# A second mixer with its products one block later and its value quarters regrouped

## The chip, the cores and the metric

One core of a Trainium2 chip runs the whole program. The metric is the time of one execution on the device, in microseconds; the time before is the median of three runs. TensorE does the matrix products, ScalarE (ACT) the activations and the copies out of PSUM, VectorE (DVE) the scans and elementwise products, GpSimd (POOL) splits weights, and SyncE (SP) issues most DMAs.

## The reference, cut to what matters

The program is one inference step of a two-layer decoder over 1024 prompt tokens and 32 sample tokens (8 sequences of 4). The second layer is a cross-decoder layer with stick-breaking attention over shared keys and values; the prompt attends to itself, each sample sequence also to 1024 cached positions, which lie in 8 pages of 128.

```python
z = jnp.einsum('bqhd,bkhd->bhqk', q, k) * (SB_HEAD_DIM ** -0.5) + bias
mask = k_pos[None, :] < q_pos[:, None]
log1mb = jnp.where(mask, jax.nn.log_sigmoid(-z), 0.0)
log_w = jnp.where(mask, z + lax.cumsum(log1mb, axis=3, reverse=True), -jnp.inf)
return jnp.einsum('bhqk,bkhd->bqhd', jnp.exp(log_w), v)
```

Sixteen heads of 64 features are worked in eight pairs. A mixing layer is followed by an output projection and an MLP, and all of them before and behind this mixer are untouched by the change.

## The kernel before, in words

`mixer_b` (L1348) is the second mixer. A **pair** of heads goes through eight **slots**, one for each tile of 128 queries (the largest tile first, `TILE_AT`), so slot 8p + n is slot n of pair p. Every engine has its own order, written out by hand, and they meet at semaphores.

TensorE's order is made by `turns` (L1711), called once for each slot. It issues five kinds of work:

- `z` (L1582): the scores of the slot's tile for both heads, into banks 3 and 4. A tile with more than 512 keys (slots 0 to 3) has upper scores at the slot's start and lower scores behind the second block. Scores wait until ScalarE has taken the earlier ones out of these banks (`gates`, L1761).
- `turn` (L1600): one **block** of transposes into bank 5 or 6, by turns. So a block waits until ScalarE has read the block two back (`turn_read`). What is turned is listed by `turns_of` (L1391): "values" and "keys" rows of the next use, "new" sample scores, a "page" of cached keys, a "pack" (a **group** of attention weights of the slot before, up to two key blocks for two heads), "sat" (sample weights) and "ys" (sample outputs).
- `follow` (L1658): the product that uses a block once ScalarE has copied it to SBUF. For a group of weights it is the product with the value rows (L1688, bank 7); for the fourth page of a half it is the sample scores of four pages (L1673, bank 2). Other blocks have none. Before the change the product of a block follows the next block (and a third, where one is placed), and the last product closes the slot.
- `third` (L1563): one third of a projection tile (queries, keys or values of the next pair), 27 of them to a pair, spread by `THIRDS_AT`. The last pair has none.
- `values` (L1692): a **quarter** of the sample's value product: two pages of each of four sequences with the turned sample weights. Four quarters make one of two sample groups of a pair, in slots 1 and 5 (`VALUES_AT`). The fourth one adds the new rows (L1707).

ScalarE's loop (L1853) takes the blocks in the same order (`read_turn`) and puts between them the `gates` of the slot's scores (two activations for a head and half), `gates_sample` (two activations on the sample scores, behind the fourth page's block) and `rows_sample` (the copy of the sample's value product, at the end of slots 1 and 5). Its copy of a group goes into one of two tiles, and waits for the product two groups back:

```python
                    if no >= 2:
                        act.wait_ge(pv_ready, no - 1)
                    act.copy(aT[no % 2][:, 0:width], bank[:, 0:width]).then_inc(turn_read, 1)
```

VectorE (L1878) scans the gates and multiplies the weights (`chain_of`), and takes the finished tile out of bank 7 (`run_out`, L1936) before the next tile's first product.

Pages come by SyncE through a ring of eight buffers (`load_page`, L1509): load l waits until load l - 8 is used. A group's sixteen value loads need four buffers a quarter, so the third quarter's loads wait for the first quarter's product and the fourth quarter's for the second; the first key loads behind them wait for the third and the fourth quarter.

Of the kernel before, what the change touches and what calls it, by code (L numbers as in the profile page):

```python
# [43 lines left out]
SG, ROWS = 4, 32  # L44
# [1303 lines left out]
def mixer_b(nc, m, own):  # L1348
# [8 lines left out]
    PAIRS = HB // 2  # L1357
    GROUPS = [(0, 4), (4, 4), (8, 1)]
    SLOTS, RING = NC, 8
# [11 lines left out]
    PACK_AFTER, ROWS_AT = 1, {0: "values", 5: "keys"}  # L1371
    KEYS_AT, NEW_AT = {-2: (0, 0), -1: (0, 1), 2: (1, 0), 3: (1, 1)}, {-2: 0, 2: 1}
    QUERIES_AT, LATER_AT, SUMS_AT, SAT_AT, VALUES_AT, YS_AT = {-3: 0}, {-1: 0, 3: 1}, {0: 0, 4: 1}, {0: 0, 4: 1}, {1: 0, 5: 1}, {2: 0, 6: 1}
    VALUES_AFTER = {0: [0], 1: [1], 3: [2]}
    WEIGHTS_AT, STORES_AT = {0: 4, 1: 5, 4: 6}, {2: "values", 6: "keys"}
    THIRDS_AT = [4, 2, 2, 2, 4, 4, 4, 5]
    THIRDS = [(0, 3), (3, 6), (6, 8)]
# [4 lines left out]
    def at(table, s, default=None):  # L1382

        out = []
        for back in (-1, 0, 1):
            p, n = s // SLOTS - back, s % SLOTS + back * SLOTS
            if 0 <= p < PAIRS and n in table:
                out.append((p, table[n]))
        return out
# [21 lines left out]
    with ExitStack() as c:  # L1411
# [150 lines left out]
        def _(pe):  # L1562
# [19 lines left out]
            def z(p, n, x):  # L1582
                c0, c1 = CHUNKS[n][x]
                tile, u = TILE_AT[n], unit_no(p, n, x, 0)
                if n == 0 and x == 0:

                    pe.wait_ge(w.tile_free[0], p * TILES + 2 * NT)
                if u:

                    pe.wait_ge(gates_ready, u)  # L1590
                for h2 in range(2):
                    last = pe.matmul(m.bank[3 + h2][:, 0:c1 - c0], q[p % 2][hr(h2), tile * P:(tile + 1) * P], k[p % 2][hr(h2), c0:c1],
                                     start=True, stop=True, skip_group_check=True)
                if x == 0:
                    for h2 in range(2):
                        last = pe.matmul(m.bank[3 + h2][:, c1 - c0 - P:c1 - c0], m.identb[:, :], m.strict[:, :], start=False,
                                         stop=True, skip_group_check=True)
                last.then_inc(z_ready, 1)
# [93 lines left out]
            def values(p, g, quarter):  # L1692
# [12 lines left out]
                if quarter == QUARTERS - 1:  # L1705
# [2 lines left out]
                                         stop=True, skip_group_check=True)  # L1708
                    last.then_inc(pvs_done, 1)

            def turns(slot, fill, d):  # L1711

                p, n = divmod(slot, SLOTS)
                quarters = [(q, g, x) for q, g in at(VALUES_AT, slot) for x in range(QUARTERS)]
                tiles = 0 <= p < PAIRS
                lower = tiles and len(CHUNKS[n]) > 1
                if tiles:
                    z(p, n, 0)
                before = None
                for i, y in enumerate(turns_of(slot)):  # L1720
                    turn(y)
                    if fill:
                        third(p, d)
                        d, fill = d + 1, fill - 1
                    if i == 1 and lower:
                        z(p, n, 1)
                    if before is not None:
                        follow(before)
                    before = y
                    for x in VALUES_AFTER.get(i, ()):  # L1730
                        if x < len(quarters):
                            values(*quarters[x])
                while fill:
                    third(p, d)
                    d, fill = d + 1, fill - 1
                if before is not None:
                    follow(before)
                if len(turns_of(slot)) < 2 and lower:
                    z(p, n, 1)
                placed = sum(len(x) for i, x in VALUES_AFTER.items() if i < len(turns_of(slot)))  # L1740
                for y in quarters[placed:]:
                    values(*y)
# [17 lines left out]
        def _(act):  # L1760
# [92 lines left out]
            for slot in range(EARLY, LAST):  # L1853
                p, n = divmod(slot, SLOTS)
                turns = turns_of(slot)
                tiles = 0 <= p < PAIRS
                lower = tiles and len(CHUNKS[n]) > 1
                due = [(x, h2) for x in range(len(CHUNKS[n])) for h2 in range(2)] if tiles else []
                if due:
                    gates(p, n, *due.pop(0))  # L1860
                for i, y in enumerate(turns):
                    read_turn(y)
                    if due and (due[0][0] == 0 or i):
                        gates(p, n, *due.pop(0))
                    if i and turns[i - 1][0] == "page" and turns[i - 1][2][2] == SG - 1:
                        gates_sample(turns[i - 1][1], *turns[i - 1][2][:2])
                if slot == EARLY:
                    act.wait_ge(landed, 48)
                    act.wait_ge(chain, 2)
                if turns and turns[-1][0] == "page" and turns[-1][2][2] == SG - 1:  # L1870
                    gates_sample(turns[-1][1], *turns[-1][2][:2])
                for x, h2 in due:
                    gates(p, n, x, h2)
                for q, g in at(VALUES_AT, slot):
                    rows_sample(q, g)

        @block.vector
        def _(dve):  # L1878
# [399 lines left out]
```

## Time and profile before

| | us |
|---|---|
| median of three runs | 2983.94 |
| the three runs | 2983.94, 2984.82, 2976.22 |
| the profiled execution | 2977.9 |
| its span | 2976.1 |

The mean granted clock of TensorE over the span is 0.986 of full speed. The second mixer's slots lie between 1365 and 2110 us of the span: pair 0 from 1363.8, pair 2 from 1556.0, pair 7 from 2034.1. In the rows below a line of the timeline gives the start, the length, the engine, the source line, the operation with its tiles and count, and in brackets how long the engine was idle before and what ended that.

### The profile page before, as it was taken

The page shows a single profiled execution, that of the slowest core. Times are in us where ns is not written, and L with a number is a line of the kernel's source. Part 1 is how long each engine was busy: PE and PEld are TensorE (multiplying, and loading weights), DVE is VectorE, ACT ScalarE, POOL GpSimd, SP SyncE. Part 2 cuts the span into 40 slices and gives each one's busy share as a digit, 9 for nine tenths or more (in the row PEclk, how much of TensorE's full clock was granted, in tenths as well). Part 3 has the DMA queues.
Part 4 walks back from the last instruction along what each step waited for, and adds up shares of the span by engine and source line. Part 5 has one row for each costly group of instructions (what it writes and reads, how often), then busy time and mean ns, then how long its engine had stood idle before and what let it go on. Part 6 is the DMA issues. An engine that isn't in the chain of part 4 may idle for free. (4 is left out here: it accounts for less than half of the span.)

```text
span 2976.1 us, 49009 instructions
## 1 busy us (share of the span) xinstructions
PE 2847.8 (96%) x19713; PEld 2609.5 (88%) x19713; DVE 1303.7 (44%) x1851; ACT 819.4 (28%) x1675; POOL 731.6 (25%) x449
## 2 busy tenths in 40 slices
PE   7999998999999999999999999998899999999998
PEld 6988887999999999986777677665799999999997
DVE  6323345433333333355556655565543333333334
ACT  5221123201110011125555655556320111001112
POOL 3222102223232232322112111210222323223231
PEclk9999998999999999999999999999899999999999
DMA  5575524222323223234343443434311111111112
GB/s 164 187 148 187 100 30 102 92 86 86 98 85 99 85 89 94 86 103 120 113 121 107 115 128 108 121 101 114 123 50 43 44 49 42 49 42 47 45 43 79
DMA packets 361448, 277.23 MB, mean 93 GB/s; under 512 B 31379, under 2 KB 352915, under 8 KB 359251
## 3 DMA queue, kind: packets, MB, share of 16 engines
q1 hardware_dynamic: 340074, 261.97, 30.3%
q10 hardware_dynamic: 21224, 13.15, 2.3%
q8 instruction: 108, 1.77, 0.3%
q14 instruction: 42, 0.34, 0.0%
HBM read 251.06 MB, written 91.11 MB: 115 GB/s over the span
## 5 line engine op out<-in xcount | busy, mean ns | idle before, releaser
L162 POOL CAST w_hi<-w_raw 128x1024 fp32r<-128x1024 f32 x193 | 206.2, 1068 | 1606.8 <-PE bank L214 904.6
L212 PE MATMUL bank<-p_u_hi,w_hi 128*128 128x352 f32 x1536 | 496.6, 323 | 7.2 <-DVE p_u_lo L2166 5.8
L212 PE MATMUL bank<-x_hi,w_hi 128*128 128x352 f32 x1536 | 496.0, 323 | 1.7 <-PEq L2256 1.7
L213 PE MATMUL bank<-p_u_lo,w_hi 128*128 128x352 f32 x1536 | 495.7, 323 | 0.0
L214 PE MATMUL bank<-p_u_hi,w_lo 128*128 128x352 f32 x1536 | 495.5, 323 | 0.0
L214 PE MATMUL bank<-x_hi,w_lo 128*128 128x352 f32 x1536 | 493.8, 321 | 0.0
L213 PE MATMUL bank<-x_lo,w_hi 128*128 128x352 f32 x1536 | 493.2, 321 | 0.0
L164 POOL TENSOR_TENSOR w_lo<-w_raw,w_hi 128x1024 fp32r<-128x1024 f32 x193 | 468.2, 2426 | 15.5
L2116 ACT ACTIVATE p_u_hi<-p_relu 128x352 fp32r<-128x352 f32 x192 | 95.7, 499 | 1207.0 <-DVE p_relu L2163 1207.0
L2172 DVE TENSOR_TENSOR h<-bank,h 128x352 f32<-128x352 f32 x384 | 198.6, 522 | 467.1 <-PE bank L214 467.1
L2166 DVE TENSOR_TENSOR p_u_lo<-p_relu_sq,p_u_hi 128x352 fp32r<-128x352 f32 x192 | 229.1, 1193 | 182.7 <-ACT p_relu_sq L2117 182.7
L212 PEld LDWEIGHTS bank<-p_u_hi,w_hi 128*128 128x128 f32 x1536 | 288.4, 188 | 12.2 <-issue 10.0
L212 PEld LDWEIGHTS bank<-x_hi,w_hi 128*128 128x128 f32 x1536 | 288.5, 188 | 3.6 <-issue 3.6
L213 PEld LDWEIGHTS bank<-x_lo,w_hi 128*128 128x128 f32 x1536 | 289.3, 188 | 0.0
L214 PEld LDWEIGHTS bank<-x_hi,w_lo 128*128 128x128 f32 x1536 | 288.6, 188 | 0.0
L213 PEld LDWEIGHTS bank<-p_u_lo,w_hi 128*128 128x128 f32 x1536 | 288.5, 188 | 0.0
L214 PEld LDWEIGHTS bank<-p_u_hi,w_lo 128*128 128x128 f32 x1536 | 288.5, 188 | 0.0
L1915 DVE TENSOR_TENSOR_SCAN square<-square,zero 128x512 f32<-128x512 f32 (+5 forms) x192 | 217.9, 1149 | 150.5 <-ACT square L1775 149.1
L2163 DVE SCALAR_TENSOR_TENSOR p_relu<-bank,rms_inverse 128x352 f32<-128x352 f32 x192 | 100.0, 521 | 270.9 <-PE bank L214 263.5
L812 PE MATMUL bank<-x_hi,w_hi 128*128 128x352 f32 x576 | 200.7, 348 | 5.3 <-DVE p_v_next L1155 2.5
L814 PE MATMUL bank<-x_hi,w_lo 128*128 128x352 f32 x576 | 186.3, 323 | 0.0
L813 PE MATMUL bank<-x_lo,w_hi 128*128 128x352 f32 x576 | 186.1, 323 | 0.0
(271 smaller groups left out, 4426.6 us busy)
## 6 DMA issues: line engine op xcount, KB each, us to landing
k_pages<-in_cache_k SPq DMA_DIRECT2D x64, 512.0 KB, 5.9
w_raw<-in_w_up SPq DMA_DIRECT2D x64, 512.0 KB, 4.0
v_pages<-in_cache_v SPq DMA_DIRECT2D x64, 512.0 KB, 4.7
w_raw<-in_w_down SPq DMA_DIRECT2D x64, 512.0 KB, 3.4
p_pages<-k_pages SPq DMA_DIRECT2D x256, 128.0 KB, 2.4
p_pages<-v_pages SPq DMA_DIRECT2D x256, 128.0 KB, 2.4
w_raw<-in_w_in_a SPq DMA_DIRECT2D x25, 512.0 KB, 4.1
h_spill<-h SPq DMA_DIRECT2D x16, 528.0 KB, 5.2
```

The costliest lines, as they stand in the source:

```text
L162: pool.tensor_copy(m.whi[slot][:, :], m.wraw[slot][:, :]).then_inc(w.hi, 1)
L164: pool.tensor_tensor(m.wlo[slot][:, :], m.wraw[slot][:, :], f32(m.whi[slot][:, :]), ALU.subtract)\
L212: pe.matmul(bank[:, 0:TW], wh, xh, start=(k == 0), stop=False)
L213: pe.matmul(bank[:, 0:TW], wh, xl, start=False, stop=False)
L214: last = pe.matmul(bank[:, 0:TW], wl, xh, start=False, stop=(k == nk - 1))
L812: pe.matmul(bank[:, 0:TW], wh, xh, start=(kk == 0), stop=False)
L813: pe.matmul(bank[:, 0:TW], wh, xl, start=False, stop=False)
L814: last = pe.matmul(bank[:, 0:TW], wl, xh, start=False, stop=(kk == KT - 1))
L1915: dve.tensor_tensor_scan(stick, stick, m.zero[:, 0:1].broadcast_to([P, hi - lo]), sticks[h2][:, hi:hi + 1] if x else 1.0, ALU.mult, ALU.ad ...
L2163: dve.scalar_tensor_tensor(out=relu[t][:, :], in0=m.bank[t][:, 0:TW], scalar=0.0, in1=m.rs[:, toks], op0=ALU.max, op1=ALU.mult).then_inc(w ...
L2166: dve.tensor_tensor(ulo[:, u, toks], sqr[t][:, :], f32(uhi[:, u, toks]), ALU.subtract)\
L2172: dve.tensor_tensor(ht, m.bank[t][:, 0:TW], ht, ALU.add).then_inc(w.tile_free[t], 1)
```

## The change

Products: `pending` holds the blocks whose product is not yet issued. A block is turned, and directly behind it comes the product of the block two back (`settle(1)`); before any third. At the end of a slot one block stays pending, and its product is issued in the next slot, behind that tile's first scores (`settle(0)`). Only the slots before the first tile, and the last ones, settle everything.

Value quarters: in slots 1 and 5 the second quarter stands directly behind the first, the third stays behind the fourth block, and the fourth moves to the next slot (2 or 6), behind its second block and lower scores. ScalarE's copy of the sample's product moves with it, from the end of slots 1 and 5 to behind the third block of slots 2 and 6 (behind the second one where the third is "ys"), and the sample gates move one block later.

For slot 1 of a middle pair (B block, P product, T third, V quarter, Z scores), TensorE's order before and after, with the start of slot 2:

```
before: Z B0 T V1 B1 T Z' P0 V2 B2 P1 B3 P2 V3 P3 V4 | Z new T page0 T Z' B0 page1 P0 B1 page2 P1 ...
after:  Z B0 T V1 V2 B1 T Z' B2 P0 B3 P1 V3 P2 | Z P3 new T page0 T Z' V4 B0 page1 B1 P0 page2 B2 P1 ...
```

```diff
--- before.py
+++ after.py
@@ -1371,7 +1371,8 @@
     PACK_AFTER, ROWS_AT = 1, {0: "values", 5: "keys"}
     KEYS_AT, NEW_AT = {-2: (0, 0), -1: (0, 1), 2: (1, 0), 3: (1, 1)}, {-2: 0, 2: 1}
     QUERIES_AT, LATER_AT, SUMS_AT, SAT_AT, VALUES_AT, YS_AT = {-3: 0}, {-1: 0, 3: 1}, {0: 0, 4: 1}, {0: 0, 4: 1}, {1: 0, 5: 1}, {2: 0, 6: 1}
-    VALUES_AFTER = {0: [0], 1: [1], 3: [2]}
+    VALUES_AFTER = {0: [0, 1], 3: [2]}
+    LAST_VALUES_AT, LAST_AFTER = {2: 0, 6: 1}, 1
     WEIGHTS_AT, STORES_AT = {0: 4, 1: 5, 4: 6}, {2: "values", 6: "keys"}
     THIRDS_AT = [4, 2, 2, 2, 4, 4, 4, 5]
     THIRDS = [(0, 3), (3, 6), (6, 8)]
@@ -1708,35 +1709,44 @@
                                          stop=True, skip_group_check=True)
                     last.then_inc(pvs_done, 1)
 
+            pending = []
+
+            def settle(left):
+
+                while len(pending) > left:
+                    follow(pending.pop(0))
+
             def turns(slot, fill, d):
 
                 p, n = divmod(slot, SLOTS)
-                quarters = [(q, g, x) for q, g in at(VALUES_AT, slot) for x in range(QUARTERS)]
+                quarters = [(q, g, x) for q, g in at(VALUES_AT, slot) for x in range(QUARTERS - 1)]
                 tiles = 0 <= p < PAIRS
                 lower = tiles and len(CHUNKS[n]) > 1
                 if tiles:
                     z(p, n, 0)
-                before = None
+                settle(0)
                 for i, y in enumerate(turns_of(slot)):
                     turn(y)
+                    settle(1)
+                    pending.append(y)
                     if fill:
                         third(p, d)
                         d, fill = d + 1, fill - 1
                     if i == 1 and lower:
                         z(p, n, 1)
-                    if before is not None:
-                        follow(before)
-                    before = y
                     for x in VALUES_AFTER.get(i, ()):
                         if x < len(quarters):
                             values(*quarters[x])
+                    if i == LAST_AFTER:
+                        for q, g in at(LAST_VALUES_AT, slot):
+                            values(q, g, QUARTERS - 1)
                 while fill:
                     third(p, d)
                     d, fill = d + 1, fill - 1
-                if before is not None:
-                    follow(before)
+                settle(1 if 0 <= slot < SLOTS * PAIRS - 1 else 0)
                 if len(turns_of(slot)) < 2 and lower:
                     z(p, n, 1)
+                assert len(turns_of(slot)) > LAST_AFTER or not at(LAST_VALUES_AT, slot)
                 placed = sum(len(x) for i, x in VALUES_AFTER.items() if i < len(turns_of(slot)))
                 for y in quarters[placed:]:
                     values(*y)
@@ -1862,17 +1872,19 @@
                     read_turn(y)
                     if due and (due[0][0] == 0 or i):
                         gates(p, n, *due.pop(0))
-                    if i and turns[i - 1][0] == "page" and turns[i - 1][2][2] == SG - 1:
-                        gates_sample(turns[i - 1][1], *turns[i - 1][2][:2])
+                    if i == LAST_AFTER + 1 - (turns[LAST_AFTER + 1:][:1] in [[("ys", q, g)] for q, g in at(LAST_VALUES_AT, slot)]):
+                        for q, g in at(LAST_VALUES_AT, slot):
+                            rows_sample(q, g)
+                    if i >= 2 and turns[i - 2][0] == "page" and turns[i - 2][2][2] == SG - 1:
+                        gates_sample(turns[i - 2][1], *turns[i - 2][2][:2])
                 if slot == EARLY:
                     act.wait_ge(landed, 48)
                     act.wait_ge(chain, 2)
-                if turns and turns[-1][0] == "page" and turns[-1][2][2] == SG - 1:
-                    gates_sample(turns[-1][1], *turns[-1][2][:2])
+                for y in turns[-2:]:
+                    if y[0] == "page" and y[2][2] == SG - 1:
+                        gates_sample(y[1], *y[2][:2])
                 for x, h2 in due:
                     gates(p, n, x, h2)
-                for q, g in at(VALUES_AT, slot):
-                    rows_sample(q, g)
 
         @block.vector
         def _(dve):
```

## Rows read from the trace of the kernel before

**Rows 1.** The page's first part: busy time, share of the span, instructions.
```profile
PE 2847.8 (96%) x19713; PEld 2609.5 (88%) x19713; DVE 1303.7 (44%) x1851; ACT 819.4 (28%) x1675; POOL 731.6 (25%) x449
```

**Rows 2.** Busy time by stretch: length, engines' busy time, clock, DMA share, GB/s.
```profile
1556.00:1651.00 95.00, 90.67 (x796) 68.20 (x792) 55.98 (x76) 54.17 (x114) 16.49 (x9) 1.00 0.41 117
...
2034.00:2109.00 75.00, 56.19 (x523) 32.73 (x519) 48.52 (x64) 47.12 (x102) 7.12 (x4) 0.89 0.35 101
...
2034.00:2046.00 12.00, 8.86 (x40) 4.46 (x38) 11.13 (x14) 8.63 (x17) 0.00 (x0) 0.69 0.03 10
```

**Rows 3.** Waits of TensorE, 1365 to 2110: total us, times, longest.
```profile
PE bank L1688 <- ACT p_weights_t L1827: 23.5, 45, 1.0
PE bank L1702 <- DMA p_pages<-v_pages: 8.8, 9, 2.3
PE bank L1623 <- ACT p_page_keys_t L1811: 4.9, 8, 0.6
...
PE bank L1673 <- ACT p_page_keys_t L1811: 4.0, 7, 0.6
```

**Rows 4.** Timeline of TensorE: slot 1 of pair 1, then of pair 2.
```profile
1481.18 0.64 PE L1702 MATMUL bank<-p_pages,p_weights_sample_t 128*32 128x128 f32 x16 [1.36 <-DMA p_pages<-v_pages]
...
1576.73 0.66 PE L1688 MATMUL bank<-p_weights_t,p_v_rows 128*64 128x128 f32 x8
1577.85 0.64 PE L1702 MATMUL bank<-p_pages,p_weights_sample_t 128*32 128x128 f32 x16 [0.46 <-DMA p_pages<-v_pages]
1578.42 0.42 PE L1707 MATMUL bank<-p_v_rows,p_weights_sample_t 32*32 32x128 f32 x8
```

**Rows 5.** Timeline of SyncE's queue: the fourth quarter's loads, pair 2.
```profile
1573.89 1.91 SPq L1521 DMA_DIRECT2D p_pages<-v_pages  x4
```

**Rows 6.** Timeline of TensorE: slot 2 of pair 2.
```profile
1583.37 1.13 PE L1592 MATMUL bank<-p_k,p_q 64*128 64x512 f32 x4
1584.43 0.44 PE L1642 MATMUL bank<-identity,p_weights 128*128 128x128 f32 x2
...
1586.12 0.44 PE L1688 MATMUL bank<-p_weights_t,p_v_rows 128*64 128x128 f32 x4 [0.82 <-ACT p_weights_t L1827]
...
1587.77 0.66 PE L1623 MATMUL bank<-identity,p_pages 128*128 128x128 f32 x4 [0.62 <-ACT p_page_keys_t L1811]
...
1590.27 0.66 PE L1688 MATMUL bank<-p_weights_t,p_v_rows 128*64 128x128 f32 x8 [0.24 <-ACT p_weights_t L1827]
```

**Rows 7.** Timeline of ScalarE: slot 2 of pair 2.
```profile
1584.55 0.69 ACT L1774 ACTIVATE p_weights<-bank,p_bias 128x512 f32<-128x512 f32 x1 [1.94 <-PE bank L1592]
...
1585.70 0.37 ACT L1827 COPY p_weights_t<-bank 128x256 f32<-128x256 f32 x1
...
1587.10 0.61 ACT L1811 COPY p_page_keys_t<-bank 128x512 f32<-128x512 f32 x1
```

**Rows 8.** Timeline of TensorE: slot 3, then slot 6 of pair 2.
```profile
1601.82 0.66 PE L1688 MATMUL bank<-p_weights_t,p_v_rows 128*64 128x128 f32 x8 [0.98 <-ACT p_weights_t L1827]
...
1637.49 0.66 PE L1688 MATMUL bank<-p_weights_t,p_v_rows 128*64 128x128 f32 x8 [0.24 <-ACT p_weights_t L1827]
...
1639.41 1.06 PE L1673 MATMUL bank<-p_page_keys_t,p_q_sample 128*32 128x512 f32 x8 [0.57 <-ACT p_page_keys_t L1811]
```

**Rows 9.** Timeline of TensorE: scores in slot 0 of pair 2, then pair 7.
```profile
1555.98 1.13 PE L1592 MATMUL bank<-p_k,p_q 64*128 64x512 f32 x4
...
1561.04 1.13 PE L1592 MATMUL bank<-p_k,p_q 64*128 64x512 f32 x4
...
2038.46 2.01 PE L1592 MATMUL bank<-p_k,p_q 64*128 64x512 f32 x4 [2.12 <-ACT square L1775]
```

**Rows 10.** Timeline of ScalarE: slot 0 of pair 7.
```profile
2034.25 0.69 ACT L1782 ACTIVATE p_weights_sample<-bank,p_bias_sample 128x512 f32<-128x512 f32 x1 [1.41 <-PE bank L1673]
...
2037.70 0.71 ACT L1775 ACTIVATE square<-bank,p_minus_bias 128x512 f32<-128x512 f32 x1
```

**Rows 11.** Timeline of TensorE: slot 4 of pair 7.
```profile
2083.37 0.44 PE L1688 MATMUL bank<-p_weights_t,p_v_rows 128*64 128x128 f32 x4 [0.95 <-ACT p_weights_t L1827]
```

## The prediction

> **What bounds the kernel now.** I read the page's first part, then the busy time by pair of heads, then TensorE's waits inside the second mixer, and last the timelines of TensorE, ScalarE and SyncE in one middle pair (pair 2) and the last one (pair 7). TensorE is busy 96% of the span [rows 1], so only what shortens its queue, or closes an idle gap in it, counts. The change touches the second mixer's slots alone, 1365 to 2110. A middle pair lasts 95 us with 90.7 busy; the last pair, which has no projection thirds between its blocks, 75 us with 56.2 busy [rows 2]. The gaps have names [rows 3]: products wait 23.5 us for the copy of their transposed weights, value quarters 8.8 for pages, page blocks 4.9 and the sample score product 4.0 for copies of page keys. Together 41.2 us, 5.2 for each of the eight pairs. That is the prize. Below I count from start to start of the blocks in pair 2, which makes each wait some 0.05 longer than the idle shown.
>
> **Slot 1: the fourth value quarter.** It starts at 1577.85 after 0.46 of idle for its pages [rows 4]; start to start, the product before it takes 1.12 where such a product takes 0.59, a wait of 0.53. Its four loads were issued from 1573.89, when the second quarter released their buffers [rows 5]: 3.96 us from release to use. After the change the second quarter stands directly behind the first, about 3.2 us earlier, and the fourth comes in slot 2, so the wait goes: 0.53. In pairs 1, 3 and 5 the same wait is longer, 1.36 of idle in pair 1 [rows 4]; I take 0.9 more for each of the three, 2.7 in all. Next to be late there is the third quarter: its four loads need the same 3.96 from the first quarter's release, and its place comes some 5.5 later. Covered.
>
> **Slot 2: the copies.** Count from the lower scores at 1583.37. Now they hold TensorE 1.06, the first group's product waits to 1586.12, the third page block to 1587.77, and a later product 0.24 [rows 6]: 0.84 + 0.78 + 0.25 = 1.87 start to start. What ends last is ScalarE's queue: gates from 1.18 (1584.55), the first copy at 2.33, gates again, the second page's copy at 3.73 (1587.10) [rows 7], and the page block 0.67 after that copy's start. After the change the fourth quarter (0.64 and 0.3 for the new rows, 0.92 start to start [rows 4]) fills part of this. The walk: scores to 1.06, quarter to 1.98, first group's block to 2.25, second page's to 2.69. The next group's block needs the first bank, whose copy starts 0.47 after its block, at 2.45, and takes 0.42: 2.87, a wait of 0.18. ScalarE goes on with gates 2.70 to 3.85, the sample row copy 0.17, and the page copy at 4.02; the third page block then starts at 4.67, with TensorE done at 3.83: a wait of 0.84. The rest waits 0.03. Left: 1.05, saved 0.82. Moving a product one block back is not moving it out of ScalarE's reach: the block of transposes ahead of it needs the same copy, because there are two banks.
>
> **Pages, in slot 2.** The buffers of the fourth quarter are now released 1.6 us after the lower scores begin, and keys of pages 2 and 3 load into them. By [rows 5] four issues take 1.91, so two loads are ready about 3.96 - 2 x 0.48 = 3.0 after release: 4.6, against 4.67 where the block is due; the last two at 5.6 against 6.3. Just covered, cost 0. If the cover is gone, as in the odd pairs, the price is the 0.9 above. At slot 6, where thirds stand between, there are 2 us to spare.
>
> **Slots 3, 5, 6.** In slot 3 the same queue of gates rules: now 0.25, a wait of 0.98 idle [rows 8], and 0.26 (1.57 start to start); after, 0.30 + 1.18, since the group's copy again ends behind two sets of gates. Saved 0.1. In slot 5 one wait of 0.16 goes. In slot 6 the idle of 0.24 and 0.57 [rows 8] (0.84 start to start) goes: each copy now has a block and a product of about 0.6 each beside it, against its own 0.65 with its start. Saved 0.84.
>
> **Slots 4 and 0: what is added.** The fourth page's score product (1.0) now follows the next tile's scores (1.18). ScalarE's sample gates, which stand in its queue ahead of that tile's gates, wait for it. In slot 4 the third block of weights comes due 5.24 after the slot's scores and the delayed queue is ready at 5.17: no cost. In slot 0 the lower scores need both sets of gates. ScalarE takes 4.2 from the sample gates (2034.25) to the end of the second set (2037.70 + 0.71) [rows 10]. After, it starts 1.18 + 1.0 + 0.14 = 2.32 in and ends at 6.53. TensorE now reaches the lower scores 5.06 after the slot begins (1555.98 to 1561.04 [rows 9]), after the change 6.05 with the product. A new wait of 0.48 in pairs 1 to 6; pair 0 has no product pending.
>
> **Changes of form.** The array's weights change shape between transposes, products, scores and quarters; by the code such changes number 67 in a middle pair before and 67 after. I take 0, with 0.5 a pair either way as the bound (a block followed by a product takes 0.58 start to start, by a third 0.41).
>
> **The ring of two.** ScalarE's copy of a group waits for the product two groups back (L1826), which TensorE now issues behind the group's own block, not before it. In slot 1 the third group's copy is freed by it at 7.86, when ScalarE has just ended its gates (7.85), and the product wants it at 9.56. Cost 0.
>
> **The last pair.** Without thirds the additions are open: in slot 0 the lower scores, which now wait 2.12 idle [rows 9], come 1.2 later; in slot 4 the product that now waits 0.95 [rows 11] and what follows come 1.3 later. Slots 1, 2, 3, 5, 6 give 0.46 + 0.8 + 0.1 + 0.2 + 0.6. Net a loss of 0.3. In this pair the granted clock was 0.69 over 2034 to 2046 [rows 2], partly the lower level of 1.2 GHz: the scores behind the 2.12 wait took 2.01, against 1.13 in pair 2 [rows 9]. I leave the clock as it is. The Trainium skill, "TensorE: Matmul & The Clock Gate", section "HAM oscillation", says that an engine which idles between bursts falls back to half clock and pays for it in the next burst. By it the two longer waits would cost another block each, 2 x 0.9, and the time would be 2969; the middle pair's waits, at a clock of 1.00 [rows 2], do not bear it out, the last pair's do.
>
> **Sum.** A middle pair: 0.53 + 0.82 + 0.1 + 0.16 + 0.84 - 0.48 = 1.97. Six of them 11.8, pair 0 another 2.4, the odd pairs 2.7, the last -0.3: 16.6 us. The profiled execution took 2977.9 (span 2976.1 and 1.8 around it), so 2961.3 on its own terms; the median of the runs shown is 6.0 higher, so 2967.
>
> **Rivals.**
> - The waits only move: every product's wait reappears at the block ahead of it, and only the quarter's wait goes: 7 x 0.53 + 2.7 = 6.4, time 2978. For it: slots 2 and 3 above, where most stays. Against: slot 6 has no gates in the way.
> - The copies cease to matter: if ScalarE keeps up everywhere and the added waits are covered too, the 41.2 of [rows 3] goes whole, time 2943. Against it stand the gates in [rows 7], 2.55 from the first to the page copy.
> - Slower by the ring: if copies in fact reach the ring before the product has freed it, each of the 11 groups of a pair that stand back to back (4 in slot 1, 3 in slot 4, 2 each in slots 5 and 6) is copied 0.6 late, and two slots on the block of transposes waits for it: 11 x 0.6 x 8 = 53 against the 17 won, time 3020. It decides where ScalarE is free over 0.5 us before the product's end; in slot 1 it has 1.0 to spare on TensorE's side.
>
> **How the numbers follow.** About 0.3% (9 us) is what a measurement of this kernel can tell from no change. Chances: the sum 0.55 (its own range, by the forms and the late pages, 2957 to 2978; a tenth of it lies within 0.3%), waits only move 0.20, copies cease to matter 0.13, ring 0.10; 0.02 for anything else slower. Faster 0.55 x 0.9 + 0.13 = 0.63, same 0.05 + 0.20 = 0.25, slower 0.12. The range, 2950 to 2981, holds the sum and the first rival and reaches towards the second.
>
> **What would show it.** Right: the line of products waiting for copies falls from 23.5 to under 8, page blocks and blocks of weights take over some 12 of it behind ScalarE; no value quarter waits in pairs 0 to 6; the lower scores show about 0.5 of idle in slot 0 of pairs 1 to 6; a middle pair lasts 93 us, the last one 75. Wrong: a middle pair under 91 or over 95, page blocks waiting for loads in slot 2, or copies on ScalarE that wait for products.

## The result, and the profile after

The median of four runs after the change is 2953.81 us (2952.19 to 2957.14), of four runs before it 2981.93 (2976.22 to 2984.82): ratio 0.9909 with the interval 0.9890 to 0.9928, or 28.1 us less. The forecast was 2967, faster by 17. The two profiled executions, 2955.4 after and 2977.9 before, differ by 22.5 only. So there are two things to explain: 22.5 in the traces where the sum had 16.6, and 5.6 more between the medians, which the traces shown so far do not hold.

The 22.5 lie inside the mixer's slots: the first slot starts at 1363.8 in both, the first work behind the last slot at 2109.3 before and 2087.0 after, and what follows takes 866.8 and 866.6. From the first scores of a pair to those of the next, in us:

| pair | 0 | 1 | 2 | 3 | 4 | 5 | 6 | 7 |
|---|---|---|---|---|---|---|---|---|
| before | 94.60 | 97.57 | 95.25 | 96.11 | 95.15 | 96.22 | 95.40 | 75.15 |
| after | 90.57 | 92.88 | 92.73 | 92.88 | 92.73 | 92.73 | 92.73 | 75.95 |
| won | 4.0 | 4.7 | 2.5 | 3.2 | 2.4 | 3.5 | 2.7 | -0.8 |

One score product of 1.0 crosses each border of pairs now. Pair 0 gives it away without taking one, pair 7 takes one without giving, so pair 0 won 3.0 and pair 7 won 0.2 by their own work.

The page's first part, of the kernel after:

```profile
PE 2839.9 (96%) x19713; PEld 2610.3 (88%) x19713; DVE 1327.0 (45%) x1851; ACT 819.1 (28%) x1675; POOL 732.3 (25%) x449
```

Instructions and shares are those of [rows 1]: nothing was added or removed, only placed. The busy time by stretch, of the kernel after (columns as in [rows 2]): pair 2, the last pair, and the start of the last pair:

```profile
1547.20:1640.00 92.80, 90.51 (x795) 68.78 (x794) 59.61 (x75) 54.09 (x114) 16.49 (x9) 1.00 0.42 120
2011.00:2087.00 76.00, 56.56 (x529) 33.34 (x528) 48.86 (x66) 47.32 (x102) 7.44 (x4) 0.91 0.36 101
2011.00:2023.00 12.00, 7.50 (x42) 3.72 (x41) 10.87 (x13) 8.07 (x16) 0.00 (x0) 0.84 0.08 22
```

TensorE is almost as busy in pair 2 as before (90.5 against 90.7 in [rows 2]) in 92.8 us instead of 95. These stretches are cut at round figures; from the first scores of the pair to those of the next, 95.25 and 92.73 us, TensorE is busy 90.92 before and 90.44 after. So of the 2.5 won 2.0 are idle time (of 4.3 us 2.3 are left) and 0.5 is busy time. Who ends the idle time now, in the waits of TensorE over the mixer, kernel after (total us, times, longest; 1365 to 2088):

```profile
PE bank L1643 <- ACT p_weights_t L1837: 9.9, 9, 2.0
PE bank L1624 <- ACT p_page_keys_t L1821: 8.1, 16, 0.8
PE bank L1593 <- ACT square L1785: 6.6, 10, 3.2
...
PE bank L1703 <- DMA p_pages<-v_pages: 2.7, 1, 2.7
PE bank L1689 <- ACT p_weights_t L1837: 0.7, 1, 0.7
...
PE bank L1624 <- DMA p_pages<-k_pages: 0.2, 1, 0.2
```

Against [rows 3] (lines of the kernel are one further down): products waiting for their own copy (L1689) fall from 23.5 to 0.7, the sample score product (then 4.0) is no longer in the list, and blocks of weights (L1643), which waited for no copy of weights before, take 9.9, page blocks (L1624) 8.1 instead of 4.9. The 8.8 of the value quarters (L1703) shrink to a single wait, which lies in the last pair.

The timeline of TensorE, kernel after: slots 0, 1, 2, 3 and 6 of pair 2, then slots 0 and 4 of pair 7:

```profile
1547.23 1.13 PE L1593 MATMUL bank<-p_k,p_q 64*128 64x512 f32 x4
1548.51 1.07 PE L1674 MATMUL bank<-p_page_keys_t,p_q_sample 128*32 128x512 f32 x8
...
1553.76 1.13 PE L1593 MATMUL bank<-p_k,p_q 64*128 64x512 f32 x4 [0.27 <-ACT square L1785]
...
1568.05 0.64 PE L1703 MATMUL bank<-p_pages,p_weights_sample_t 128*32 128x128 f32 x16
...
1574.40 1.13 PE L1593 MATMUL bank<-p_k,p_q 64*128 64x512 f32 x4
1575.46 0.64 PE L1703 MATMUL bank<-p_pages,p_weights_sample_t 128*32 128x128 f32 x16
...
1577.87 0.44 PE L1689 MATMUL bank<-p_weights_t,p_v_rows 128*64 128x128 f32 x4
1579.09 0.66 PE L1624 MATMUL bank<-identity,p_pages 128*128 128x128 f32 x4 [0.78 <-ACT p_page_keys_t L1821]
...
1591.09 0.66 PE L1624 MATMUL bank<-identity,p_pages 128*128 128x128 f32 x4 [0.23 <-ACT p_page_keys_t L1821]
...
1592.73 0.66 PE L1643 MATMUL bank<-identity,p_weights 128*128 128x128 f32 x4 [0.99 <-ACT p_weights_t L1837]
...
1628.24 0.66 PE L1689 MATMUL bank<-p_weights_t,p_v_rows 128*64 128x128 f32 x8
1629.09 1.06 PE L1674 MATMUL bank<-p_page_keys_t,p_q_sample 128*32 128x512 f32 x8
...
2017.56 1.13 PE L1593 MATMUL bank<-p_k,p_q 64*128 64x512 f32 x4 [3.16 <-ACT square L1785]
...
2060.61 0.66 PE L1643 MATMUL bank<-identity,p_weights 128*128 128x128 f32 x4 [2.00 <-ACT p_weights_t L1837]
```

The third quarter (1568.05) and the fourth (1575.46, now behind the lower scores) start without idle. In slot 2 the first product (1577.87) has no wait, and the page block behind it has the one of 0.78 that is left. In slot 3 both waits stand at blocks, and in slot 6 (1628.24, 1629.09) none is left. In slot 0 the lower scores wait 0.27, in pair 7 3.16 instead of 2.12 [rows 9], and the block in slot 4 of pair 7 waits 2.00.

The timeline of ScalarE, kernel after: slot 0, its second gates, and the end of slot 1 of pair 2:

```profile
1549.64 0.69 ACT L1792 ACTIVATE p_weights_sample<-bank,p_bias_sample 128x512 f32<-128x512 f32 x1 [2.68 <-PE bank L1674]
...
1552.99 0.72 ACT L1785 ACTIVATE square<-bank,p_minus_bias 128x512 f32<-128x512 f32 x1
...
1570.81 0.47 ACT L1784 ACTIVATE p_weights<-bank,p_bias 128x256 f32<-128x256 f32 x1 [1.54 <-DVE p_weights L1933]
```

The sample gates start 2.41 into the slot, behind the moved product, and the second set of gates ends at 1553.71, when the lower scores are released. The third line is a wait that the prediction did not foresee, taken up at the end.

### The profile page after: what moved, and what is told of

Its sections match the earlier page's. It is cut to its first block and busy times, and to the rows that moved or that the text cites. A ratio compares the mean times of both kernels' runs of the same rounds, so it can differ in the third digit from the quotient of the medians.

```text
span 2953.6 us, 49009 instructions
## 1 busy us (share of the span) xinstructions
PE 2839.9 (96%) x19713; PEld 2610.3 (88%) x19713; DVE 1327.0 (45%) x1851; ACT 819.1 (28%) x1675; POOL 732.3 (25%) x449
## 5 line engine op out<-in xcount | busy, mean ns | idle before, releaser
L212 PEld LDWEIGHTS bank<-p_u_hi,w_hi 128*128 128x128 f32 x1536 | 288.7, 188 | 12.2 <-issue 10.0
L1927 DVE TENSOR_TENSOR_SCAN square<-square,zero 128x512 f32<-128x512 f32 (+5 forms) x192 | 233.8, 1239 | 94.9 <-ACT square L1785 94.7
```

The lines of the kernel that those rows point to most:

```text
L212: pe.matmul(bank[:, 0:TW], wh, xh, start=(k == 0), stop=False)
L1927: dve.tensor_tensor_scan(stick, stick, m.zero[:, 0:1].broadcast_to([P, hi - lo]), sticks[h2][:, hi:hi + 1] if x else 1.0, ALU.mult, ALU.ad ...
```

## The experiments

All ratios are against the kernel before, run beside the experiments on the same chip, in three sets: medians 2983.9 (11 runs, 2977.0 to 2989.2), 2983.6 (9 runs) and 2985.9 (7 runs). Of each edit the deciding lines are shown, not all that follow from them. Two theories stood: the waits are taken away as the sum has it, or they only move behind the block ahead.

**The products alone.** The change, with all value quarters at their old places:

```diff
-    VALUES_AFTER = {0: [0, 1], 3: [2]}
-    LAST_VALUES_AT, LAST_AFTER = {2: 0, 6: 1}, 1
+    VALUES_AFTER = {0: [0], 1: [1], 3: [2]}
+    LAST_VALUES_AT, LAST_AFTER = {}, 1
```

> Only the products move (two blocks back, over the slot's end); quarters stay as before. My reading, by waits: slot 1 keeps its wait for the fourth quarter's pages (0.53, more in pairs 1, 3, 5), slot 2 saves 0.25 only because the same copies behind the gates hold the blocks, slots 3, 5, 6 save 0.2 + 0.16 + 0.84, slot 0 pays 0.34: about 1.1 a pair, 8 us in all, ratio 0.997. If the quarters are the whole gain: 0 to 1 us, ratio 1.000. If the order of products is the whole gain: 20 us, ratio 0.993.

Measured: 2973.47 (2972.99 to 2982.1), ratio 0.9973 (0.9960 to 0.9985). Two waits of TensorE in it, 1365 to 2112:

```profile
PE bank L1643 <- ACT p_weights_t L1837: 16.5, 17, 2.0
PE bank L1703 <- DMA p_pages<-v_pages: 11.8, 11, 3.0
```

As expected. Of the 23.5 that products waited, 16.5 come back at blocks of weights: without the quarter in slot 2, moving the product one block back buys little. And slot 1, shorter by its own waits, lets the fourth quarter wait for its pages longer, 11.8 instead of 8.8.

**The value quarters alone.** The kernel before with the new `VALUES_AFTER` and `LAST_VALUES_AT`, the fourth quarter and the sample's copy in slots 2 and 6, products as they were:

```diff
-    VALUES_AFTER = {0: [0], 1: [1], 3: [2]}
+    VALUES_AFTER = {0: [0, 1], 3: [2]}
+    LAST_VALUES_AT, LAST_AFTER = {2: 0, 6: 1}, 1
```

> Only the quarters move; products stay one block back and close the slot. My reading: the wait for pages goes (0.53 a pair and some 3 us more in the odd pairs), the fourth quarter fills 0.6 of slot 2's wait, two quarters side by side save 0.3 of shape changes: 1.5 a pair, 14 to 15 us, ratio 0.995. If the products are the gain: under 6 us, ratio 0.998. If keys come late behind the fourth quarter: waits of page blocks for loads in slot 2 of 0.5 and more.

Measured: 2961.83 (2959.60 to 2962.52), ratio 0.9928 (0.9914 to 0.9942). That is 22 by medians, more than expected, and 16.1 by the spans of the profiles (2976.1 and 2960.0), about as expected. TensorE's waits, 1365 to 2112:

```profile
PE bank L1689 <- ACT p_weights_t L1831: 17.0, 37, 1.0
...
PE bank L1703 <- DMA p_pages<-v_pages: 1.3, 1, 1.3
```

By the medians the quarters bring three quarters of the gain: they end the wait for pages and fill TensorE in slot 2 while ScalarE works, so that the products' waits fall from 23.5 to 17.0 although no product was moved. The extra 6 by medians, the same size as the gap in the main result, go with this part.

The four profiles also show how the two parts add up. Pairs 0 to 6 took 670.3 us before, 663.6 with the products alone, 656.0 with the quarters alone and 647.2 with both: 6.7, 14.3 and 23.1 less. The product that crosses the border into pair 7 is 1.0 of the first and the last of these, so the work itself gains 5.7, 14.3 and 22.1: together 2 us more than the parts by themselves. The last pair, 75.2, 82.5, 71.5 and 76.0 in these four, is left out here; it differs between executions of one kernel, as the next profiles show.

**The changed kernel again**, unedited, on the chip of these runs:

> The changed kernel again. By the two traces, 22.5 us of span: ratio 0.9925. By the medians of the first runs, 28 us: ratio 0.991. Which of the two holds tells whether the mixer's slots are the whole of it.

Measured: 2954.14 (2952.59 to 2957.70), ratio 0.9903 (0.9886 to 0.9919). So the medians hold, and it is the first profile of before that was a short execution of that kernel.

**The kernel before, profiled twice more**, to see what its executions differ in:

> The kernel before, unchanged, for a second profile: its medians lie 4 to 6 us above the execution that was profiled first. If the waits of value quarters for pages vary from run to run, they hold the difference, in slot 1 and in the last pair; if it is the stages around the mixer, the slots are as long as before and the rest is longer.

> The kernel before once more, for a third profile: the same two readings, 0 to 10 us above the first profile, in the waits for pages and in the last pair by the one, outside the mixer by the other.

Measured: 2983.74 and 2980.18, beside 2977.9 for the first profile. In the first of the two the pairs 1, 2 and 3 took 97.5, 96.9 and 98.1, in the second 96.0, 95.5 and 95.6. Stretches of the first, 2 to 3 us each, in its pairs 2 and 3 (columns as in [rows 2], the granted clock is the third figure from the right):

```profile
1587.00:1589.00 2.00, 1.21 (x10) 0.80 (x11) 1.85 (x2) 2.00 (x5) 0.00 (x0) 1.00 0.46 131
1589.00:1591.00 2.00, 2.00 (x15) 1.50 (x15) 1.79 (x3) 0.84 (x2) 0.00 (x0) 0.63 0.12 36
1591.00:1593.00 2.00, 2.00 (x15) 1.66 (x13) 0.00 (x0) 1.17 (x2) 0.00 (x0) 0.52 0.33 95
...
1675.00:1677.00 2.00, 0.42 (x8) 0.18 (x4) 1.93 (x4) 0.00 (x0) 0.00 (x0) 1.00 0.85 245
1677.00:1679.00 2.00, 1.73 (x28) 1.05 (x28) 0.00 (x0) 0.27 (x1) 1.90 (x1) 0.81 0.67 195
1679.00:1682.00 3.00, 3.00 (x21) 2.41 (x20) 1.36 (x1) 1.92 (x6) 2.85 (x2) 0.56 0.60 174
```

And TensorE's timeline of the same execution there:

```profile
1588.82 0.66 PE L1623 MATMUL bank<-identity,p_pages 128*128 128x128 f32 x4 [0.62 <-ACT p_page_keys_t L1811]
1589.40 1.07 PE L1688 MATMUL bank<-p_weights_t,p_v_rows 128*64 128x128 f32 x8
...
1677.27 0.64 PE L1702 MATMUL bank<-p_pages,p_weights_sample_t 128*32 128x128 f32 x16 [1.85 <-DMA p_pages<-v_pages]
...
1678.19 1.21 PE L1592 MATMUL bank<-p_k,p_q 64*128 64x256 f32 x4
```

Behind the waits of slot 2 (0.82 and 0.62, as in [rows 6]) and behind the 1.85 for the fourth quarter's pages the clock went to its lower level of 1.2 GHz for some 3 us: a product took 1.07 where it takes 0.66, the next tile's scores 1.21 where they take 0.70. Slot 2 of pair 2 lasted 15.8 for 14.5, and in pair 3 16.0, so 1.3 to 1.5 each. The third profile has the same waits in slot 2, and 1.21 for the pages in pair 1, at a clock of 1.00 throughout pairs 0 to 6; the first has one such fall, in pair 1. So the same wait costs the clock in some executions and not in others. The two profiles of the changed kernel have a clock of 1.00 in all of pairs 0 to 6.

Neither reading holds the whole difference. The second profile is 5.8 longer than the first: it enters the mixer 1.3 later, takes 3.8 more in pairs 0 to 6 (674.1 for 670.3) and 1.5 more in the last pair, and 0.7 less behind it. The third is 2.3 longer although its pairs 0 to 6 take 1.8 less (668.5): its last pair takes 3.9 more, 79.1 for 75.2. There the clock fell too. Slot 4 of the last pair, in the first profile and then in the third:

```profile
2080.41:2087.47 7.06, 5.49 (x49) 3.37 (x45) 6.21 (x9) 5.49 (x10) 0.00 (x0) 1.00 0.06 18
```

```profile
2077.68:2086.26 8.58, 7.01 (x50) 4.40 (x46) 6.32 (x9) 5.50 (x11) 0.00 (x0) 0.80 0.04 13
```

Slot 5 behind it took 10.56 at a clock of 1.00 in the first, 12.17 at 0.86 in the second and 12.81 at 0.75 in the third. So these executions of the kernel before are longer mostly by falls of the clock, in two places: behind waits in pairs 0 to 6, which the change takes away or shortens, and in the last pair, where waits stay.

**The fourth quarter back**, at the end of its own slot, with the second behind the first and the products as changed:

```diff
-    LAST_VALUES_AT, LAST_AFTER = {2: 0, 6: 1}, 1
+    LAST_VALUES_AT, LAST_AFTER = {}, 1
-                quarters = [(q, g, x) for q, g in at(VALUES_AT, slot) for x in range(QUARTERS - 1)]
+                quarters = [(q, g, x) for q, g in at(VALUES_AT, slot) for x in range(QUARTERS)]
```

> The change, with the fourth quarter back at the end of slots 1 and 5 (the second one still beside the first). My reading: no wait for pages there either, since the fourth quarter's loads start 3 us earlier, but slot 2 has no quarter to fill its wait: 0.8 a pair, 6 to 7 us slower than the changed kernel. If the later release of the key pages costs in the changed kernel: equal or faster than it.

Measured: 2966.23 (2963.47 to 2969.55), ratio 0.9942 (0.9928 to 0.9956): 12 slower than the change, not 6 to 7. TensorE's waits, 1365 to 2112:

```profile
PE bank L1643 <- ACT p_weights_t L1837: 16.5, 17, 2.0
...
PE bank L1703 <- DMA p_pages<-v_pages: 6.4, 6, 3.0
```

The 16.5 against 9.9 is the cover in slot 2 that was expected to go, 6.6: a block of weights waits 0.82 there in each of the eight pairs. In the profile pairs 0 to 6 took 653.6, 6.4 longer than in the changed kernel, which is the size expected; the other 5.4 are the last pair, 81.3 for 76.0. What the expectation missed is the second line, 2.3 of it in pairs 1, 3 and 4 and 4.1 in the last pair: joining the first two quarters does not by itself get the pages in time where TensorE reaches the fourth early; moving it to slot 2 does in pairs 0 to 6.

**No product carried over the end of a slot.** This separates the one part of the change that the sum books as a loss:

```diff
-                settle(1 if 0 <= slot < SLOTS * PAIRS - 1 else 0)
+                settle(0)
```

> The change, but every slot issues its last product itself. My reading: the new wait of slot 0 (0.34) and of slots 0 and 4 of the last pair (2 x 1.2) go, while slots 3 and 5 wait 0.1 to 0.2 for their last copy: within 3 us of the changed kernel, rather 1 to 2 faster. If the product held over the slot's end is what hides the copies: 0.5 and more in each of five slots, 20 us slower than the changed kernel.

Measured: 2951.20 (2950.69 to 2951.47), ratio 0.9894 (0.9877 to 0.9910), 2.9 below the changed kernel beside it. Slot 0 of a middle pair takes 10.43 (11.90 with the product of 1.0 moved in), and the lower scores' wait falls:

```profile
PE bank L1593 <- ACT square L1785: 3.9, 3, 2.1
```

It was 6.6 in 10 waits. In a middle pair the carried product is a loss behind slot 7, as booked: slots 7 and 0 together take 21.30 without it, 21.77 with it. Behind slot 3 it costs nothing there (slots 3 and 4: 22.71 and 22.68), but 1.0 in the last pair (17.72 and 18.73). Behind slots 1 and 5 it is worth 0.1 each (slots 1 and 2 together take 25.19 without it, 25.08 with it).

**Sample gates behind the next tile's first gates**, another way to the same end (ScalarE's `gates_sample` of a slot's last page is put off):

```diff
-                        gates_sample(y[1], *y[2][:2])
+                        late.append((y[1], *y[2][:2]))
```

> The change, with the sample gates of a slot's last page moved behind the next tile's first gates on ScalarE. My reading: lower scores in slot 0 no longer wait (0.34 in six pairs), in the last pair slots 0 and 4 give about 1.1 each: 4 us less than the changed kernel, ratio to the kernel before some 0.0015 lower. If VectorE's sample chain, which now starts later, matters: none of it, or waits of the sample blocks for it.

Measured: 2952.30 (2949.97 to 2953.70), ratio 0.9894 (0.9879 to 0.9909): some 2 of the 4 by medians, with an interval that overlaps the changed kernel's (0.9886 to 0.9919). In the profile slot 0 gave 0.34 a pair, as its wait was, which is 2.0 in six pairs. What the last pair gives cannot be told from one profile, since executions of it differ by more.

**The lower gates of slots 2 and 3 cut in two.** By the sum, what is left waits for copies that stand in ScalarE's queue behind two sets of gates. So the last set's two activations are put behind two different blocks:

```diff
+    SPLIT_AT = {2: 4, 3: 3}
+                    elif due and n in SPLIT_AT and due[0] == (1, 1) and i == SPLIT_AT[n]:
+                        gates(p, n, 1, 1, 0)
+                    elif due and n in SPLIT_AT and due[0] == (1, 1) and i == SPLIT_AT[n] + 1:
+                        gates(p, n, *due.pop(0), 1)
```

> The change, with the second set of lower gates in slots 2 and 3 cut in its two activations, each put behind a copy that TensorE waits for. My reading (ScalarE's queue holds the blocks): the waits of 0.03 + 0.78 idle in slot 2 and 0.99 of 0.23 + 0.99 in slot 3 go, 1.8 to 2 a pair, 15 us less than the changed kernel. If what is left there is the two banks or the array's shapes: no change. If VectorE's weights are next: half of it, with new waits for VectorE's weights.

Measured: 2950.44 (2947.68 to 2953.22), ratio 0.9891 (0.9876 to 0.9907): some 4 instead of 15, and again the intervals overlap. Slot 3 gave 0.78 a pair (10.87 to 10.09), slot 2 nothing (15.00 to 14.97). Its waits of TensorE, 1365 to 2112 (lines one further down again):

```profile
PE bank L1690 <- ACT p_weights_t L1845: 3.6, 10, 0.7
...
PE bank L1625 <- ACT p_page_keys_t L1829: 1.8, 8, 0.2
...
PE bank L1625 <- ACT p_weights_t L1845: 1.7, 6, 0.3
PE bank L1625 <- DMA p_pages<-k_pages: 1.3, 5, 0.3
```

and its timeline of TensorE, slot 2 of pair 2:

```profile
1576.05 0.44 PE L1690 MATMUL bank<-p_weights_t,p_v_rows 128*64 128x128 f32 x4
1576.70 0.91 PE L1625 MATMUL bank<-identity,p_pages 128*128 128x128 f32 x4 [0.21 <-DMA p_pages<-k_pages]
```

The page block no longer waits 0.78 for ScalarE, it waits for its keys: 0.21 for the first load, and some 0.25 more within the block (0.91 for 0.66) for the second. It starts 4.12 after the lower scores (1572.58), its second half at 4.59; the prediction's walk had the first two loads ready at 4.6 and the block due at 4.67. That cover was as thin as said. The rest of what was won comes back further down the slot, as waits of page blocks for copies of weights of up to 0.3 (the third line above). The gates still have to be done before the slot's later copies; that this is the reason is read from ScalarE's order, not tested.

**Both of the last two:**

> Late sample gates and split gates together. If they are separate waits: the sum of the two, about 19 us less than the changed kernel. If one only uncovers the other: no more than the larger.

Measured: 2947.66 (2941.08 to 2950.88), ratio 0.9873 (0.9858 to 0.9888), 6.5 below the change: their measured gains add, at a smaller size than expected. In the profile a middle pair takes 91.6 for 92.7, which is 0.34 + 0.78; the medians alone, with runs 9.8 apart, would not show it.

**The parts that helped, together.** No product is carried behind slots 3 and 7 (it stays carried behind all others), and the gates are cut in two, by the lines above, in slot 3 alone:

```diff
+    SPLIT_AT = {3: 3}
-                settle(1 if 0 <= slot < SLOTS * PAIRS - 1 else 0)
+                settle(1 if 0 <= slot < SLOTS * PAIRS - 1 and n % 4 != 3 else 0)
```

> The change, but slots 3 and 7 issue their last product themselves (so ScalarE's sample gates do not stand behind the next tile's scores), and in slot 3 the second set of lower gates is cut and put behind two copies. From the runs before: slot 0 gives back 0.47 in six pairs, the last pair about 2.5, slot 3 0.78 in eight pairs: 11 us less than the changed kernel, about 2943, ratio 0.986. If the cut in slot 3 only moves its wait into slot 4: 5 us less, 2949.

Measured: 2943.79 (2942.43 to 2946.31), ratio 0.9859 (0.9842 to 0.9875). This version beats both kernels: the changed one's intervals, 0.9890 to 0.9928 and 0.9886 to 0.9919, lie above its own. TensorE's waits, 1365 to 2112:

```profile
PE bank L1625 <- ACT p_page_keys_t L1829: 8.1, 16, 0.8
...
PE bank L1594 <- ACT square L1793: 3.8, 3, 2.1
PE bank L1690 <- ACT p_weights_t L1845: 3.6, 10, 0.7
PE bank L1644 <- ACT p_weights_t L1845: 1.0, 1, 1.0
```

The blocks of weights wait 1.0 instead of 9.9. Of the 8.1 of the page blocks 6.3 are slot 2's (0.79 in each pair), behind which the keys' loads stand, and 1.8 are slot 3's.

## Why the prediction was right, and where its size was off

In the pairs that the prediction walked through, the mechanism was right step by step; the size was 11.5 short (16.6 of 28.1). Of this 5.9 are terms of the sum, short of the 22.5 in the traces, and 5.6 the step from the profile to the median. A middle pair, forecast and measured (start to start in pair 2):

| step | forecast | measured |
|---|---|---|
| slot 1, the quarter's wait | 0.53 | 0.53 |
| slot 2, the copies | 0.82 (1.05 left) | 0.83 (0.19 and 0.85 left) |
| slot 3 | 0.1 (0.30 and 1.18 left) | 0.2 (0.30 and 1.06 left) |
| slots 5 and 6 | 0.16 and 0.84 | 0.16 and 0.84 |
| slot 0, the new wait | -0.48 | -0.34 |
| changes of form | 0 (0.5 either way) | 0.30, by what is left of the pair's 2.52 |
| sum | 1.97 | 2.52 |

- **Slots 1, 2, 5, 6:** right. In slot 2 the forecast of 0.84 of wait at the third page block stands against 0.85, at the same block, behind the same gates.
- **Pages in slot 2:** right. The keys cost 0.2 in one block of the whole mixer; the cut gates showed how near they are.
- **Slots 0 and 4:** right in kind. The sample gates start 2.41 into the slot (forecast 2.32), and the lower scores wait 0.34 in place of 0.48, because they come due later than the sum had them (6.19 for 6.05). Slot 4 cost nothing in a middle pair. The runs without the carried product show the loss to be this one.
- **Slot 3:** right, and here the first rival holds with the change too: two products waited 0.98 and 0.24 before, two blocks wait 0.23 and 0.99 now.
- **Changes of form:** counted the same, but not equal in price: quarters and thirds take a little less in the new neighbourhood, blocks of weights and scores a little more, and over the whole pair the busy time falls from 90.92 to 90.44. Of these 0.48 some 0.2 are in the waits counted start to start, which are longer than the idle; 0.30 remain, within the bound of 0.5. Together with slots 0 and 3 this makes the 0.55 by which a middle pair was too small, 3.3 in six of them and 0.6 in pair 0.
- **The odd pairs:** the step took 0.9 each over the other pairs for the longer wait for pages. Pairs 3 and 5 gave 0.7 and 1.0 over pair 2, pair 1 gave 2.2. In pair 1 of the first profile the clock fell behind the 1.36 wait of [rows 4], and slot 2 took 15.96 for 14.52; the price of the wait left this out. Together 3.9 for 2.7.
- **The last pair:** 0.2 won where 0.3 lost was forecast. The two waits grew as said, to 3.16 and 2.00. But three executions of before differ by 3.9 in this pair, so that the sum came out near is luck as far as one profile on each side goes.
- **From the profile to the median:** this step failed most. It added the 6.0 by which the median lay above the first profile of before, as if they were no part of what changes. But the changed kernel's median lies 1.6 below its profile, and four of the 5.6 us are executions of before that are longer than the one profiled. Falls of the clock in pairs 0 to 6 explain little of this in the traces: with 1, 3 and 0 of them the three profiles of before take 671.0 there on average, 0.7 above the first; their last pairs, whose waits the change keeps, lie 1.8 above the first on average. The runs without a profile point to the clock as well. Of the 27 executions of before beside the experiments, the eight with a mean granted clock of 0.981 to 0.983 have a median of 2985.8, the nine with 0.985 or 0.986 one of 2981.3; eight of the changed kernel have 0.985 to 0.988. But in which part of the span the clock was low is not recorded for them. The spread of the runs does not settle it: 2.9 with the quarters alone (5 runs), 9.1 with the products alone (7) and 12.2 before (11), but also 9.8 with both changes to the gates (4), where in pairs 0 to 6 of the profile the clock is at 1.00. So that the waits which the change removes are behind the 5.6 is argued, not shown.

**The clock** was weighed for the last pair alone, because [rows 2] have it at 1.00 in pair 2; the fall in pair 1 of the same profile was not counted. In pairs 0 to 6 of the kernel before it fell behind some waits and not behind others of the same length. In the last pair of the changed kernel it fell as it had before the change. The scores behind the 3.16 wait took 1.13, but directly behind them the clock went down:

```profile
2019.00:2022.00 3.00, 1.66 (x8) 1.13 (x7) 3.00 (x5) 3.00 (x7) 0.00 (x0) 0.52 0.00 0
```

It was 0.51 in the four us that follow, and the blocks of four transposes at 2020.18 and 2021.58 took 1.11 and 1.12, for some 0.65. The same scores took 1.56 in the second profile of the changed kernel, and 2.01 before the change [rows 9]. Behind the 2.00 wait in slot 4 it stayed at 1.00 in the first profile of the changed kernel and fell in the second. Slot 4 of the last pair in the two:

```profile
2055.45:2064.80 9.35, 6.74 (x55) 3.59 (x53) 7.25 (x10) 6.10 (x12) 0.00 (x0) 1.00 0.10 28
```

```profile
2056.65:2067.97 11.32, 8.73 (x55) 4.81 (x53) 7.36 (x10) 6.11 (x12) 0.00 (x0) 0.77 0.08 23
```

So the price of 0.9 for each of the two waits did not appear at the first, where the clock was already low behind the shorter wait, and was 2.0 at the second in one execution of two. The rule of the Trainium skill, "TensorE: Matmul & The Clock Gate", section "HAM oscillation", that idling between bursts drops the engine to half clock, agrees with the rows in which the clock fell, among them the second profile of before, where the product behind 0.62 of idle took 1.07; with the third profile, and with slot 4 in the first of these two, it does not agree. The time that the prediction gave by it, 2969, is not the one measured.

**The rivals.** That the waits only move would have left 2978. It holds for the products by themselves (16.5 of 23.5 returned at the next block), which gained 8, and, outside slot 3, fails with the quarter beside them. That copies cease to matter (2943) is wrong for the change: 18 us of the waits left (9.9 and 8.1) are behind ScalarE's copies. The ring of two, the rival on the slower side, has no trace: no group's copy on ScalarE shows a wait for a product (L1689) in the whole mixer.

The last pair is left open in part: it took 75.2, 76.7 and 79.1 in three profiles of before, 76.0 and 78.0 in two of after, with a clock of 0.88, 0.91 and 0.85 over 2034 to 2112 in those of before. Slots 4 and 5 are longer where the clock was low in them. Why it fell there in some executions and not in others was not settled. A third tile for the copies of groups was not tried.

## What to carry to other kernels

A product moved back by one block gains little while the block ahead of it needs the same engine's queue; put other work of about the copy's length in the gap, here a value quarter, and both moves pay. When a wait on TensorE is removed, do not carry the distance between the profile and the median over unchanged: profile the kernel twice more first, and see whether the clock falls behind that wait in some executions, and how far the stretches differ that the change leaves alone. A wait that closes shows at once which cover behind it was thin, as with the key loads behind the cut gates.

## What was not expected of the hardware

- The same idle of TensorE, 0.82 and 0.62 us close together or 1.2 to 1.9 for pages, left the clock at 1.00 in one execution and brought it to half for about 3 us in another: one fall in pairs 0 to 6 of the first profile of before, three in the second, none in the third, at 1.3 to 1.5 us each.
- In slot 0 of the last pair a longer wait of TensorE did not make the scores behind it slower: they took 2.01 behind 2.12 of idle before, 1.13 and 1.56 behind 3.16 after.
- A wait on another engine appeared where a slot got shorter. At the end of slot 1 the gates of the next tile now wait for VectorE to release its weights. The wait of ScalarE in the kernel after, 1365 to 2088:

```profile
ACT p_weights L1784 <- DVE p_weights L1933: 12.8, 9, 1.5
```

It is 1.54 in pair 2 (the line at 1570.81 above) and costs nothing yet, since TensorE does not wait for those gates there; a slot 1 made shorter again would meet it.
